# Seven block products in place of eight in the middle half of two output products

### What does this kernel compute?

```python
# diff_attention
o = rms_norm(o, subln) * (1.0 - lam_init)
return o.reshape(B, S, H * 2 * d) @ w_o
# gla
o = rms_norm(o, g_norm).reshape(B, S, GLA_VAL_DIM) * jax.nn.silu(r.astype(jnp.float32))
return o.astype(x.dtype) @ w_o
# reference, for each layer i
h = layer_norm(DN_ALPHA * h + y, ln_g[i, 0], ln_b[i, 0])     # y: the mixer's output
f = squared_relu_mlp(h, mlp_w1[i], mlp_w2[i])
h = layer_norm(DN_ALPHA * h + f, ln_g[i, 1], ln_b[i, 1])
```

### What does the change do?

In both output products column quarters 1 and 2 are now taken as a pair: depth blocks 8 to 15 plainly first (`rest_tiles`), then depth blocks 0 to 7 by seven products (`seven_products`, taken out of `fast_pair`). Quarter 0 and quarter 3 stay as they were; quarter 3 uses banks 0 and 4 again. The sums of activations are formed from `F` in the memory of `X`, which is not in use then. The group that holds seven products counts as two groups, so that an output product has five steps in place of four. In the MLP the same functions run in the same order as before.

```diff
+        x_at = nc.sbuf_base
         X = sb("X", [P, KT, 2, SEQ], F32R)
+        head_forms = nc.alloc_sbuf_tensor_at("head_forms", [P, 4, KPT, 2, P], F32R, offset=x_at)
+        head_whole = nc.alloc_sbuf_tensor_at("head_whole", [P, 2, KPT, SEQ], F32, offset=x_at + 4 * KPT * 2 * P * 4)
...
+            def load_out(g, w, u):                                   # SyncE
+
+                load_group(g, w, 0)
+                for j, (n, k) in enumerate(REST):
+                    sp.wait_ge(lo_ready, 4 * (g + 1) + j - 3)
+                    sp.dma_start(raw[:, j], w[:, KPT * k:KPT * (k + 1), (n + 1) * COLS:(n + 2) * COLS]
+                                 ).then_inc(raw_full[j], 16)
+                load_quarters(g + 2, w, 0, 1)
+                load_behind(g + 4, w, 0, u, [(3, k) for k in range(TILES)])
...
-            with sp.Fori(0, QUARTERS) as q:
-                load_group(q + G_WO, w_o, COLS * q)
+            load_out(G_WO, w_o, U_WO)
...
+            def out_sum(u, w):                                       # GpSimd
+                pool.wait_ge(w_summed, 3 * u + 1)
+                pool.dma_start(raw[:, 1], w[:, KPT:2 * KPT, 2 * COLS:3 * COLS], accum_op=ALU.add).then_inc(w_added, 16)
...
+            def seven_products(g, b, reads, formed, forms, new):     # TensorE
...
+                product(g, 0, b, plain(0, 0), True)
+                pe.wait_ge(form_lo, formed)
+                product(g, 1, b + 1, form(S1), True)
+                pe.wait_ge(res_added, reads + 1)
+                product(g, 2, b, form(S2), False)
+                product(g, 3, b + 3, plain(KPT, 0), new)
+                pe.wait_ge(res_added, reads + 2)
+                product(g, 4, b, form(S3), False)
+                pe.wait_ge(res_added, reads + 3)
+                product(g, 5, b + 1, form(S4), False)
+                pe.wait_ge(res_added, reads + 4)
+                product(g, 6, b, plain(KPT, 1), False)
...
+            def out_pair(g, r, ready, formed):
+
+                rest_tiles(g + 1, ((3, 6), (5, 2)), ((0, 0), (0, 1), (1, 0), (1, 1)), ready)
+                pe.wait_ge(res_added, r + 1)
+                seven_products(g + 2, 0, r + 5, formed, head_forms, False)
+
+            def last_out_group(g, low, high, acts, L):
+
+                pe.wait_ge(res_added, low)
                 rows_pass(g, 0, acts)
-                pe.wait_ge(res_added, 2 * r)
+                pe.wait_ge(res_added, high)
...
-            out_groups(G_WO + 1, 1, QUARTERS - 2, F)
-            last_out_group(G_WO + 3, 3, F, 1)
+            out_pair(G_WO, 0, lambda j: (o_lo, 2 * j + 2), FORMED_WO + 4)
+            last_out_group(G_WO + 4, 11, 2, F, 1)
...
-            with act.Fori(0, 2) as q:
-                split_all(q + (G_WO + 2))
+            head_form_hi(FORMED_WO)                                  # ScalarE
+            seven_hi(G_WO + 2, G_WO + 2, U_WO)
+            split_all(G_WO + 4, G_WO + 3)
...
+            def out_pair(g, f, r, formed, ready):                    # VectorE
+
+                def rest_adds():
+                    add_part(1, 1, 6, 4 * (g + 1) + 3)
+
+                whole_heads(ready, 4 * g)
+                head_form_sums(formed)
+                head_form_lo(formed)
+                quarter_sums(g + 2, f, rest_adds)
+                add_part(0, 2, 5, 4 * (g + 1) + 4)
+                add_part(1, 2, 2, 4 * (g + 1) + 4)
+                dve.wait_ge(res_added, r + 5)
+                fast_adds(g + 2, r + 5, 0, 1)
+                split_lo(g + 4, 0)
+                dve.wait_ge(res_added, r + 9)
+                add_part(0, 1, 3, 4 * (g + 2) + 8)
+                add_part(1, 1, 0, 4 * (g + 2) + 8)
+                split_lo(g + 4, 1)
+                add_part(0, 2, 1, 4 * (g + 2) + 8)
+                for t, q, at in ((0, 1, 10), (1, 1, 11), (0, 2, 12), (1, 2, 9)):
+                    dve.wait_ge(res_added, r + at)
+                    dve.bn_stats(ln_stats[:, t, q, :], res[:, t, q * COLS:(q + 1) * COLS]).then_inc(ln_dve, 1)
+                split_lo(g + 4, 2)
+                split_lo(g + 4, 3)
...
             out_window(G_WO, 0, 0, ROWS_WO, True, True, True, 2)
-            with dve.Fori(1, QUARTERS - 1) as q:
-                out_window(q + G_WO, q, q, q + ROWS_WO, True)
-            ln_window(G_WO + 3, 3, ROWS_WO + 3, 1)
+            out_pair(G_WO, G_WO + 2, 0, FORMED_WO, (o_lo, 4))
+            ln_window(G_WO + 4, RES_OUT - 1, ROWS_WO + 1, 1)
...
```

More of the change, by code:

```diff
@@ L69 @@
 G_WO = 3 * PAIRS
-G_MLP = [G_WO + QUARTERS, 0]
+OUT_STEPS = QUARTERS + 1
+G_MLP = [G_WO + OUT_STEPS, 0]
 G_GLA = G_MLP[0] + MLP_STEPS
@@ L73 @@
 G_GWO = G_VR + 2 * GLA_HEADS
-G_MLP[1] = G_GWO + QUARTERS
+G_MLP[1] = G_GWO + OUT_STEPS
 COLS_MLP = [2 * PAIRS, 2 * PAIRS + 4 * CHUNKS + 4]
 COLS_GLA = 2 * PAIRS + 4 * CHUNKS
-RES_MLP = [QUARTERS, 2 * QUARTERS + 8 * CHUNKS - 2]
-RES_GWO = QUARTERS + 8 * CHUNKS - 2
+RES_OUT = 7
+RES_GWO = RES_OUT + 8 * CHUNKS - 2
+RES_MLP = [RES_OUT, RES_GWO + RES_OUT]
 ROWS_WO = PAIRS
-ROWS_MLP = [ROWS_WO + QUARTERS, 0]
+ROWS_MLP = [ROWS_WO + 2, 0]
 ROWS_VR = ROWS_MLP[0] + 2
 ROWS_GWO = ROWS_VR + 2 * GLA_HEADS
-ROWS_MLP[1] = ROWS_GWO + QUARTERS
+ROWS_MLP[1] = ROWS_GWO + 2
 S1, S2, S3, S4 = range(4)
 PRODUCTS = 7
-FORMED = [0, 4 * CHUNKS]
-UNITS = [0, 2 * CHUNKS - 1]
+REST = ((0, 2), (1, 2), (0, 3), (1, 3))
+U_WO = 0
+U_GWO = 2 * CHUNKS
+UNITS = [U_WO + 1, U_GWO + 1]
+FORMED_WO = 0
+FORMED_GWO = 4 + 4 * CHUNKS
+FORMED = [FORMED_WO + 4, FORMED_GWO + 4]
 LN_BANKS = (5, 6, 7)
@@ L221, in build @@
         w_summed = sem("w_summed")
+        head_added = sem("head_added")
         w_added = sem("w_added")
@@ L309, in load_quarters, with load_behind @@
                                  ).then_inc(raw_full[j], 16)
-            def load_rest(g, w, row, q, u):
-                for j, (n, k) in enumerate(((0, 2), (1, 2), (0, 3), (1, 3))):
+            def load_behind(g, w, row, u, blocks):
+                for j, (n, k) in enumerate(blocks):
                     if j == 0:
@@ L317, in load_rest @@
                         sp.wait_ge(lo_ready, 4 * g - (3, 2, 0)[j - 1])
-                    sp.dma_start(raw[:, j], w[:, bass.ds(row + KPT * k, KPT), (q + n) * COLS:(q + n + 1) * COLS]
+                    sp.dma_start(raw[:, j], w[:, bass.ds(row + KPT * k, KPT), n * COLS:(n + 1) * COLS]
                                  ).then_inc(raw_full[j], 16)
+            def load_rest(g, w, row, q, u):
+                load_behind(g, w, row, u, [(q + n, k) for n, k in REST])
+            def load_out(g, w, u):
[6 more added lines that the diff above has]
+                load_behind(g + 4, w, 0, u, [(3, k) for k in range(TILES)])
             for q in range(QUARTERS):
@@ L359, in _ @@
                 load_group(2 * h + (G_VR + 1), w_in, COLS * h + (2 * KEY + D))
-            with sp.Fori(0, QUARTERS) as q:
-                load_group(q + G_GWO, w_go, COLS * q)
+            load_out(G_GWO, w_go, U_GWO)
             load_mlp(1)
@@ L375, in load_gb @@
                     pool.dma_start(ln_gb[:, n, :], src[layer, i].partition_broadcast(P)).then_inc(gb_loaded, 16)
+            def out_sum(u, w):
+                pool.wait_ge(w_summed, 3 * u + 1)
+                pool.dma_start(raw[:, 1], w[:, KPT:2 * KPT, 2 * COLS:3 * COLS], accum_op=ALU.add).then_inc(w_added, 16)
             def weight_sums(m):
-                for u in range(UNITS[1]):
+                for u in range(2 * CHUNKS - 1):
                     ch, q = u // 2, u % 2 * 2
@@ L430, in _ @@
             load_gb(0, 0)
+            out_sum(U_WO, w_o)
             ln_powers(1)
@@ L480, in _ @@
             load_gb(1, 0)
+            out_sum(U_GWO, w_go)
             ln_powers(3)
@@ L691, in _, with product, mm @@
                 (1, 0): lambda: turn_output(2 * c, 0), (1, 1): lambda: turn_output(2 * c + 1, 1)})
[L693 to L703, removed]
+            def product(g, p, bank, stationary, start):
+                def mm(o, w, m, first, last):
+                    return pe.matmul(o, w, m, start=first, stop=last or not start, skip_group_check=not start)
+                acc = ps[:, bank, :]
+                pe.wait_ge(hi_ready, 4 * g + p + 1)
+                for k in range(KPT):
+                    a_hi, a_lo = stationary(k)
+                    mm(acc, a_hi, hi[:, p % TILES, k, :], start and k == 0, False)
+                    mm(acc, a_lo, hi[:, p % TILES, k, :], False, False)
+                pe.wait_ge(lo_ready, 4 * g + p + 1)
+                for k in range(KPT):
+                    a_hi, a_lo = stationary(k)
+                    m = mm(acc, a_hi, lo[:, p % TILES, k, :], False, k == KPT - 1)
+                m.then_inc(w_used, 2 if p == PRODUCTS - 1 else 1)
@@ new lines, in seven_products, with plain, form @@
+            def seven_products(g, b, reads, formed, forms, new):
+                def plain(k0, t):
+                    return lambda k: (F[:, k0 + k, 0, blk(t)], F[:, k0 + k, 1, blk(t)])
+                def form(f):
+                    return lambda k: (forms[:, f, k, 0, :], forms[:, f, k, 1, :])
```

(160 more changed lines are left out.)

12 lines of the change are left out of this document (4 added, 8 removed).

### What does the profiler show before the change?

One profiled execution on the slowest core, in us unless ns is written; L12 is line 12 of the kernel. 1 busy time (PEld: TensorE's weight loads), 2 busy tenths in 40 slices (PEclk: granted clock), 3 DMA queues, 4 the chain that ended last, 5 costly groups with the idle time before them and its releaser, 6 DMA issues.

```text
span 2171.6 us, 27784 instructions
## 1 busy us (share of the span) xinstructions
PE 2156.7 (99%) x11162; PEld 1846.8 (85%) x11162; DVE 1512.7 (70%) x1278; ACT 994.4 (46%) x831; POOL 128.4 (6%) x109
## 2 busy tenths in 40 slices
PE   9999999999999999999999999999999999999997
PEld 8888888988888888888888888889888888888886
DVE  5554555869668678768677566658796696686685
ACT  5443443445445454445454344334554454454541
POOL 3000000200000000000030111102000000000000
PEclk9999999999999999999999999999999999999999
DMA  9545546557766866766546445646477567568572
GB/s 319 166 156 181 174 174 231 176 155 218 248 183 184 272 192 193 249 188 219 188 146 233 160 155 174 233 174 195 137 264 236 156 212 252 180 187 271 188 239 96
DMA packets 214045, 431.88 MB, mean 199 GB/s; under 512 B 6912, under 2 KB 6912, under 8 KB 212944
## 3 DMA queue, kind: packets, MB, share of 16 engines
q1 hardware_dynamic: 204672, 406.09, 55.4%
q0 software_dynamic: 8864, 23.93, 5.2%
q10 hardware_dynamic: 432, 0.79, 0.1%
HBM read 428.68 MB, written 2.10 MB: 198 GB/s over the span
## 4 chain that ended last, share of the span: by engine, by line
PE 99%; issue 0%; DVE 0%; DMA 0%; ACT 0%; POOLq 0%; POOL 0%
PE ps L492 71%; PE ps L732 12%; PE ps L784 5%; PE ps L778 5%; PE ps L776 5%; PE ps L563 1%; DMA res<-in_x_dram 0%; PE ps L873 0%; PE ps L661 0%; DVE res L1420 0%; PE ps L642 0%; DVE res L1411 0%; ACT hi L908 0%; DVE X L1239 0%; ACT X L933 0%
## 5 line engine op out<-in xcount | busy, mean ns | idle before, releaser
L1227 DVE TENSOR_TENSOR lo<-raw,hi 128x2048 fp32r<-128x2048 f32 x328 | 751.3, 2303 | 306.9 <-ACT hi L908 304.9
L908 ACT ACTIVATE hi<-raw 128x2048 fp32r<-128x2048 f32 x327 | 624.1, 1916 | 571.0 <-PE ps L492 412.7
L492 PE MATMUL ps<-X,hi 128*128 128x512 f32 (+1 forms) x3008 | 700.1, 378 | 1.5 <-DVE X L1239 0.9
L492 PEld LDWEIGHTS ps<-X,hi 128*128 128x128 f32 x3008 | 542.6, 189 | 95.6 <-DVE X L1239 1.1
L492 PE MATMUL ps<-X,lo 128*128 128x256 f32 x2816 | 386.9, 283 | 0.0
L492 PEld LDWEIGHTS ps<-X,lo 128*128 128x128 f32 x2816 | 373.2, 191 | 12.8
L1062 ACT ACTIVATE hi<-raw 128x2048 fp32r<-128x2048 f32 x98 | 186.6, 1916 | 194.8 <-DVE raw L1470 143.9
L1466 DVE TENSOR_TENSOR lo<-raw,hi 128x2048 fp32r<-128x2048 f32 x98 | 224.2, 2288 | 57.8 <-ACT hi L1062 57.8
L492 PE MATMUL ps<-hi,X 128*128 128x512 f32 x768 | 246.7, 396 | 0.0
L492 PE MATMUL ps<-hi,F 128*128 128x512 f32 x768 | 240.5, 391 | 0.0
L776 PE MATMUL ps<-hi,F 128*128 128x512 f32 x448 | 174.3, 389 | 0.0
(11 more groups left out here) (142 smaller groups left out, 1563.1 us busy)
## 6 DMA issues: line engine op xcount, KB each, us to landing
raw<-in_mlp_w_dram SPq DMA_DIRECT2D x256, 1024.0 KB, 5.6
raw<-in_gla_w_in_dram SPq DMA_DIRECT2D x48, 1024.0 KB, 5.3
raw<-in_attn_w_qkv_dram SPq DMA_DIRECT2D x47, 1024.0 KB, 5.2
raw<-in_attn_w_o_dram SPq DMA_DIRECT2D x16, 1024.0 KB, 6.0
raw<-in_gla_w_o_dram SPq DMA_DIRECT2D x16, 1024.0 KB, 5.6
raw<-in_mlp_w_dram POOLq DMA_DIRECT2D x14, 1024.0 KB, 8.4
work<-in_ln_g_dram POOLq DMA_DIRECT2D x4, 1024.0 KB, 8.2
work<-in_ln_b_dram POOLq DMA_DIRECT2D x4, 1024.0 KB, 10.5
```

Source lines behind the costliest of these rows:

```text
L492: return pe.matmul(o, w, m, start=start, stop=stop)
L908: act.activation(hi[:, j], raw[:, j], ACT.Copy).then_inc(hi_ready, 1)
L1227: dve.tensor_tensor(lo[:, j], raw[:, j], hi[:, j].bitcast(F32), ALU.subtract).then_inc(lo_ready, 1)
```

### How long did it take before?

| what | before |
|---|---|
| time, median of 3 (lowest, highest) | 2173.97 us (2173.35, 2174.0) |
| profiled execution | 2173.33 us |
| its span in the trace | 2171.6 us |
| TensorE matmuls busy | 2156.7 us (99%), 11162 of them |
| VectorE busy | 1512.7 us (70%), 1278 instructions |
| ScalarE busy | 994.4 us (46%), 831 instructions |
| GpSimd busy | 128.4 us (6%) |
| HBM | 198 GB/s over the span |
| chain that ended last | TensorE 99% |
| granted TensorE clock | 0.998 |

### Faster or slower?

The edit cost 0.56% of the run time.

The change made the kernel slower: 2185.86 us, median of 5 (2185.47 to 2186.19), beside 2173.91 us for the kernel before; ratio 1.0056, interval 1.0044 to 1.0067, or 11.95 us.

What follows compares the result with a forecast made beforehand. TensorE was taken to bound the kernel, with VectorE's added work making it wait: each product loses about 8 us and saves 2.7, plus 5.5 us, twice, 2185 us; predicted 2184 us, range 2175 to 2190.

Steps and rivals of the forecast that it cites:

- The saving, 5.4 us for both products: Both output products: 12 fewer matmuls on TensorE in each, worth 2.72 us each, 5.4 us in all, if nothing stalls.
- VectorE's time at the front: Each pair's start: VectorE free at 332.3 us, combinations to 339, sums to 355, additions to 357; TensorE waits 3 us.
- The estimate of 28 us more work for VectorE: Per output product: three low-half tiles, three weight sums, twelve combination operations, six PSUM additions more on VectorE, some 28 us.
- The two waits at the last quarter: Last quarter: TensorE waits 2.6 us for bank 0, then 2.5 us before its third tile, both for VectorE.
- The list of losses: Per output product: TensorE loses about 8 us in waits for VectorE (3, 2.6, 2.5) and saves 2.7.
- The way to the other side: ScalarE and VectorE through the front sooner, additions in time: half or more of the saving stays, about 2169 us; faster 0.10.

### Why was the prediction right?

**The main cause.** In each output product the change takes 2.72 us of matmuls from TensorE and gives VectorE 23 us of work (46.5 us more busy in both) in a stretch where TensorE then waits for it: TensorE loses 8.54 us per product, less the 2.72 saved, 11.6 us for both of 11.95 measured. With the sums of activations at the front of that work formed for 8 columns only (and ScalarE's copies of them likewise), 10.1 of the 11.95 us came back (2175.77 us); with VectorE's work at the last quarter put in another order as well, the kernel took 2170.56 us, below the 2173.9 of before.

**The saving, 5.4 us for both products: right as a price.** Block products go at 2.72 us each, and with the sums of activations made small and the other order at the last quarter the kernel was 3.3 us faster than before; the remaining 2.1 us were not followed up.

**VectorE's time at the front: right to about 1 us.** The prediction had VectorE free at 332.3 us, done with the combinations at about 339, with the third low half at 355 and with the addition that TensorE waits for at 357. The rows show 332.6, 340.2, 355.5 and 357.4, in an execution that is 0.4 us later throughout. TensorE was said to lose 3 us there and lost 3.40. The longest stretch, from the first low half of the sums to the end of the third, was taken from rows of the MLP, in which the same operations stand in the same order; it took 15.25 us there and here. The estimate of 28 us more work for VectorE was too much; VectorE was busy 23 us longer. It counted twelve operations for the combinations of activations, and ten run on VectorE. Operations one behind the other also overlap: they start 2.20 us apart where one shows 2.29. The Trainium skill (VectorE: DVE Perf Modes, The perf-mode tier table) gives 2293 ns for an operation of this kind with 2048 float32 elements; the trace agrees, with 2.29 us for the low halves and the sums of weights.

**The two waits at the last quarter: right in kind, too large.** The prediction had 2.6 us for two additions ahead of the bank, with a low half perhaps in front, and 2.5 us for the addition, statistics and low half ahead of the third tile; by starts of matmuls the trace has 1.61 and 1.80. The low half was not in front of the bank: a block product at a lower clock made TensorE come so late that VectorE had finished it. With 12 extra matmuls in the pause, which kept the clock up, the low half stood there and the wait was 2.40 us. For the third tile, VectorE's row up to its low half (the second tile's low half, an addition, four statistics, the third tile's low half) adds up to 8.0 us in durations and took 7.5, as the operations overlap; that would be most of what 2.5 us was too large by. With the low halves put ahead of the additions and statistics, and a bank that is free, both waits all but went (0.4 us was left) and the kernel took 2180.48 us, 5.4 us less, so they were VectorE's.

**The lower clock: not foreseen.** Behind the 3.4 us of idle time a block product took 4.45 us in place of 2.72. The list of losses had no term for these 1.73 us. With the pause filled by 12 extra matmuls into a bank that nobody reads, the clock stayed at full speed and the kernel took 2184.62 us: 1.2 us of a possible 3.5 came back, since about 1 us in each product was then waited for at the last quarter.

**How far the total is luck.** The parts measured 3.40, 1.73, 1.61 and 1.80 us, 8.54 together, where 3, nothing, 2.6 and 2.5 had been named, 8.1 together. The mechanism, VectorE's queue ahead of TensorE at these three places, is the one that was forecast. That the sum came out at 2185 us beside the measured 2185.86 is in part luck: the missing clock and the waits that were too large nearly cancel, and only some of that (about 1 us in each product) is because the one takes from the other.

**The way to the other side, VectorE and ScalarE quicker at the front and about 2169 us,** did not come about in the changed kernel. With that front made small and the end in order the kernel took 2170.56 us: over half of the saving stays, as this rival said, but 1.6 us less than its figure.

**Left open.** Whether the sums of activations can be formed earlier, in idle time of VectorE ahead of the output product, or on GpSimd, was not tried. Nor was a smaller step: the addition that TensorE waits for at the front stands third in a row of three that takes 2.00 us, and it was not put first. In the complete computation, with the better order at the last quarter alone, the change still costs 0.31%.

### What carries over to other kernels?

A trade of matmuls for sums has to be priced on the engine that forms the sums, in the stretch where they are formed: here 2.7 us less on TensorE was worth nothing, as it put 23 us on a queue that TensorE had to wait for. Follow that queue in order and put dates on it, row by row, from a place in the same kernel where the same operations already run. And when one engine waits for another again and again, a loss on the one that waits (here the clock) is in part paid out of its next wait, about 1 of 1.73 us in this kernel: add up dates of the engine that sets the pace, not waits of the other.

### What did the runs show of the hardware?

After 3.4 us without a matmul TensorE started again at 357.49 us, and the granted clock fell right behind that: in windows of the kernel after it was 1.00 up to 358.0 us, 0.50 from 358.5 to 361.5 and 1.00 again from 362 on. Its mean from 357.4 to 361.9 us was 0.62, and the 12 matmuls there took 4.45 us in place of 2.72. In the second output product the slow stretch began a little later behind the pause and reached into the next block product, so that the two took 4.16 and 3.03 us; the loss of both, 1.75 us, is the same. Behind the pauses of 1.6 and 1.8 us, and behind one of 2.4 us where 12 extra matmuls had filled the first pause, the granted clock stayed at 1.00. The Trainium skill (TensorE: Matmul & The Clock Gate, Part 1) states that the clock gate has two states, 1.2 and 2.4 GHz. The trace agrees: the two levels that it shows, 0.50 and 1.00, are one to two.

Additions and subtractions on VectorE that follow one another start closer than their durations: 2.20 us apart for 128x2048, where one shows 2.28 to 2.29, and 0.60 us for the addition of 128x512 out of PSUM, where one shows 0.68.
